# Seven weight loads of a mixture-of-experts stage, asked for behind the landing of its first two token gathers

## The chip, the cores and the metric

One core of a Trainium2 chip runs the kernel. The metric is device time in microseconds from the first to the last instruction of a launch, the median of several launches. Lower is better.

## The reference

One layer of a decoder runs over 512 prompt tokens and 32 sample tokens (544 rows of 1024 floats). A linear recurrence and a short convolution are merged and projected by `w_out`; the result goes through 32 experts, of which each token uses two; a projected per-layer embedding is added at the end. All data are float32.

```python
x = x + (jax.nn.sigmoid(ga) * y_a + jax.nn.sigmoid(gb) * y_b) @ w_out
x = x + hier_moe(rmsnorm(x, g_ffn), w_rg, b_rg, w_re, b_re, w_gate, w_up, w_down)
x = x + jax.nn.sigmoid(rmsnorm(x, g_ple) @ w_ple_gate) * (p @ w_ple_proj)

# hier_moe, for every expert e:
hid = silu(t @ w_gate[e]) * (t @ w_up[e])          # w_gate, w_up: 1024 x 256 per expert
out += combine[:, e] * (hid @ w_down[e])           # w_down: 256 x 1024 per expert
```

Each expert has three matrices of 1 MB (1024 KB), so all experts together are 96 MB, and every one of them is read once.

## The kernel before

The kernel is written engine by engine: each stage is a `Block` with one instruction list for SyncE (`sync`, here SP), GpSimd (POOL), TensorE (PE), ScalarE (ACT) and VectorE (DVE), ordered by semaphores. All engines meet at the end of a block. Four blocks matter, in this order.

1. The mixing block (recurrence, convolution, branch products). It ends near 753 us of the profile.
2. The routing block. PE multiplies by `w_out` token tile by token tile (`project`, L1276) and routes each of the five tiles in the order `ORDER`; DVE chooses the experts and builds `tb`, the table with the rows of each expert. SP first asks for the matrices of experts 1 to 3, then stores the five tiles of new rows to `token_rows` in DRAM (`x1_dram`, L1247), each when it is ready. Then, once all of `w_out` has been multiplied (`wo_ready`), it asks for experts 4 and 5 and for `wpp`, the 1 MB matrix of the embedding projection: seven loads of 1 MB. It ends the block by waiting for the row stores (`x1_out`).
3. The expert block. For each expert POOL gathers its rows, at most `CAP` = 64, from `token_rows` into `xg` (L1564), PE transposes them (`turn`, L1597), multiplies by gate and up (`gate_up`, L1608), transposes the hidden rows (L1631) and multiplies by down (`down`, L1621); ACT and DVE do what lies between, and POOL scatters the result to `expert_rows` (L1573). PE starts with `turn(0)`, `turn(1)`, `gate_up(0)`; then, for each expert e, it does the hidden rows of e, `gate_up(e+1)`, `turn(e+2)` and `down(e)`. The matrices lie in six sets of buffers: expert e uses set e mod 6. So SP asks for gate and up of expert e+6 once `gate_up(e)` is done (`gu_ready`), and for down of e+5 once `down(e-1)` is done (`dn_ready`). The program's list of SP in this block begins with this loop, so the first load that it asks for is that of expert 6. Behind the experts come the two halves of `w_ple_gate` and `g_final`, in the same queue, and then the reads of the expert rows (`load_rows`, L1531). PE ends the block with two products by `wpp` (`ple_proj`, L471), which wait for `pp_loaded`.
4. The last block adds the expert rows, does the gated embedding, normalises and stores.

The loads of SP run in one queue (q1), POOL's gathers and scatters in another (q0), and both on the same 16 DMA engines. The gathers signal `gathered[0]` (experts 0, 2, ...) and `gathered[1]` (experts 1, 3, ...), by 16 each time. A load of an expert is two helper calls:

```python
def load_gate_up(sp, e):
    sp.dma_start(wg[e % 6], ...).then_inc(gu_loaded[e % 6], 16)
    sp.dma_start(wu[e % 6], ...).then_inc(gu_loaded[e % 6], 16)

def load_down(sp, e):
    sp.dma_start(wdn[e % 6], ...).then_inc(dn_loaded[e % 6], 16)
```

Of the kernel before, what the change touches and what calls it, by code (L numbers as in the profile page):

```python
# [26 lines left out]
P = 128  # L27
# [103 lines left out]
def layer(nc, a, o):  # L131
# [73 lines left out]
    with ExitStack() as ctx:  # L205
# [3 lines left out]
        def sem(name):  # L209
            return ctx.enter_context(nc.semaphore(name))  # L210


        W = sb("weights", [P, 2, KT, 512])
        arena = sb("arena", [P, sum(s for _, s in MIX)])
        R, at = {}, 0
        for name, size in MIX:
# [132 lines left out]
        wpp = W_flat[:, 6144:8192].rearrange("p (k n) -> p k n", k=2)  # L349
# [42 lines left out]
        pp_loaded = sem("ple_proj_loaded")  # L392
# [53 lines left out]
        def tok(t):  # L446
            return slice(t * P, t * P + TOK[t])
# [27 lines left out]
        def load_gate_up(sp, e):  # L475

            sp.dma_start(wg[e % 6], a["w_gate"][0, e].rearrange("(p k) n -> p k n", k=KT)).then_inc(gu_loaded[e % 6], 16)
            sp.dma_start(wu[e % 6], a["w_up"][0, e].rearrange("(p k) n -> p k n", k=KT)).then_inc(gu_loaded[e % 6], 16)

        def load_down(sp, e):  # L480
            sp.dma_start(wdn[e % 6], a["w_down"][0, e].rearrange("(p k) n -> p k n", k=2)).then_inc(dn_loaded[e % 6], 16)
# [756 lines left out]
        with nc.Block() as block:  # L1238

            @block.sync  # L1240
            def _(sp):
                for e in (1, 2, 3):
                    load_gate_up(sp, e)
                    load_down(sp, e)
                for i, t in enumerate(ORDER):
                    sp.wait_ge(x1_ready, i + 1)
                    sp.dma_start(x1_dram[tok(t), :], x1[0:TOK[t], t, :]).then_inc(x1_out, 16)  # L1247
                sp.wait_ge(wo_ready, NT)
                for e in (4, 5):
                    load_gate_up(sp, e)  # L1250
                    load_down(sp, e)
                sp.dma_start(wpp, a["w_ple_proj"][0].rearrange("(k p) n -> p k n", p=P)).then_inc(pp_loaded, 16)

                sp.wait_ge(x1_out, 16 * NT)

# [252 lines left out]
        gathered = [sem(f"gathered{i}") for i in range(2)]  # L1508
# [20 lines left out]
        def load_rows(sp, t, landed):  # L1529
            rows = y_dram.rearrange("(k t) d -> t k d", k=2)[tok(t)]  # L1530
            sp.dma_start(yk[t][0:TOK[t]], rows).then_inc(landed, 16)  # L1531

        with nc.Block() as block:

            @block.sync
            def _(sp):
                for e in range(NE - 6):
                    sp.wait_ge(gu_ready, e + 1)
                    load_gate_up(sp, e + 6)
                    if e:  # L1540
                        sp.wait_ge(dn_ready, e)
                        load_down(sp, e + 5)
                sp.wait_ge(dn_ready, NE - 6)
                load_down(sp, NE - 1)
                for c in range(2):
                    sp.wait_ge(dn_ready, NE - 5 + 2 * c)
                    if c:
                        sp.dma_start(gfin, a["g_final"].unsqueeze(0).to_broadcast([P, D])).then_inc(gf_loaded, 16)
                    sp.dma_start(wpg[c], a["w_ple_gate"][0][:, 512 * c:512 * c + 512].rearrange("(k p) n -> p k n", p=P)).then_inc(ple_w, 16)
                for s in range(2):  # L1550
                    sp.wait_ge(y_out[s], 16 * (NE // 2))
                for t in range(NT):
                    load_rows(sp, t, y_in[t])
# [451 lines left out]
```

## Time and profile before

| | us |
|---|---|
| median of three runs | 1222.99 |
| lowest and highest run | 1220.28, 1223.65 |
| the profiled execution, its own time | 1231.61 |
| span of the profiled execution, first to last instruction | 1229.8 |
| PE busy in the span | 1133.2 (92%) |
| DVE, POOL, ACT busy | 641.3, 290.3, 245.9 |

The profiled execution is a single one and took 8.62 us longer than the median. Times in the trace are microseconds from the start of its span. An engine's busy share is a mean over stages with different limits, so the rows of the stage around the change count for more than this table.

### The profile page before, as it was taken

The numbers are of one execution on the slowest core, as the hardware profiler recorded it, in microseconds if no ns is written. First come the engines' busy times: TensorE is split into PE (matmuls) and PEld (weight loads), VectorE is DVE, ScalarE is ACT, GpSimd is POOL, SyncE is SP. The second block draws the span as 40 slices with busy tenths as digits, with TensorE's granted clock in tenths as the row PEclk, the third lists the DMA queues.
The fourth block names the chain that finished last, engine by engine and source line by source line (L and its number), as shares of the span: only waits on it lengthen the run. The fifth ranks groups of instructions, "written<-read, shape, count | busy, mean of one in ns | idle before, by whom it ended". The sixth has DMA issues, their size and how long they took to land. (4 is left out here: it accounts for less than half of the span.)

```text
span 1229.8 us, 15391 instructions
## 1 busy us (share of the span) xinstructions
PE 1133.2 (92%) x5839; PEld 817.8 (67%) x5839; DVE 641.3 (52%) x1279; ACT 245.9 (20%) x446; POOL 290.3 (24%) x242
## 2 busy tenths in 40 slices
PE   4999999999999999899999998898599998887896
PEld 3888888788888877688888884446355554443442
DVE  6356777846477777545535453444234333332655
ACT  3142220104222111341111000111012211112221
POOL 2204221222331113244343440010132221121000
PEclk9999989999999899999999998897699999899998
DMA  6223211321512135222223417303699999997301
GB/s 222 70 71 105 69 35 55 109 86 35 172 39 69 37 108 177 76 70 90 82 69 103 147 49 300 163 35 151 227 386 390 376 383 397 396 399 289 122 34 39
DMA packets 96466, 191.57 MB, mean 156 GB/s; under 512 B 10454, under 2 KB 73766, under 8 KB 84104
## 3 DMA queue, kind: packets, MB, share of 16 engines
q1 hardware_dynamic: 90500, 181.21, 41.0%
q0 software_dynamic: 5440, 8.94, 2.3%
q8 instruction: 48, 0.79, 0.3%
q10 hardware_dynamic: 452, 0.42, 0.1%
q14 instruction: 26, 0.21, 0.1%
HBM read 180.17 MB, written 17.98 MB: 161 GB/s over the span
## 5 line engine op out<-in xcount | busy, mean ns | idle before, releaser
L1093 PE MATMUL ps<-arena,weights 128*128 128x272 f32 x2240 | 535.5, 399 | 6.5 <-DVE arena L765 3.4
L1093 PEld LDWEIGHTS ps<-arena,weights 128*128 128x128 f32 x2240 | 426.6, 192 | 99.5 <-issue 5.1
L583 POOL TENSOR_TENSOR weights<-weights 128x512 f32<-128x512 f32 x160 | 216.7, 1362 | 516.0 <-PE ps L1093 460.1
L1608 PE MATMUL ps<-arena 128*64 128x256 f32 x864 | 108.1, 407 | 16.0 <-DMA arena<-in_w_up 15.9
L1608 PEld LDWEIGHTS ps<-arena 128*64 128x64 f32 x864 | 63.7, 146 | 50.8 <-DMA arena<-in_w_up 17.6
L1686 DVE TENSOR_SCALAR arena<-arena 64x256 f32<-64x256 f32 x32 | 9.1, 286 | 140.5 <-ACT arena L1650 140.5
L1276 PE MATMUL ps<-weights,arena 128*128 128x512 f32 (+1 forms) x160 | 72.0, 653 | 4.2 <-PEq L483 4.2
L627 ACT ACTIVATE arena<-ps 128x272 f32<-128x272 f32 x80 | 31.1, 393 | 219.3 <-PE ps L1093 219.3
L1573 POOL DMA_INDIRECT expert_rows<-arena x32 | 29.3, 914 | 187.1 <-DVE arena L1702 182.1
L771 DVE TENSOR_TENSOR arena<-arena 128x272 f32<-128x272 f32 x40 | 39.8, 996 | 48.7 <-ACT arena L627 48.4
L1863 PE MATMUL ps<-arena 128*128 128x512 f32 (+1 forms) x160 | 63.0, 594 | 1.4 <-DVE arena L1932 1.4
L1276 PEld LDWEIGHTS ps<-weights,arena 128*128 128x128 f32 (+1 forms) x160 | 28.6, 195 | 42.5 <-issue 42.4
L1108 PE MATMUL ps<-weights,arena 128*128 128x256 f32 x256 | 55.6, 379 | 0.0
L1108 PEld LDWEIGHTS ps<-weights,arena 128*128 128x128 f32 x256 | 48.6, 190 | 6.7
L1129 PE MATMUL ps<-arena 128*128 128x64 f32 (+1 forms) x448 | 52.2, 271 | 0.8 <-DVE arena L904 0.8
L1621 PE MATMUL ps<-arena 128*64 128x512 f32 x216 | 52.2, 604 | 0.6 <-DVE arena L1711 0.6
L1129 PEld LDWEIGHTS ps<-arena 128*128 128x128 f32 (+1 forms) x448 | 50.5, 187 | 3.1 <-DVE arena L904 1.2
L1863 PEld LDWEIGHTS ps<-arena 128*128 128x128 f32 (+1 forms) x160 | 25.8, 174 | 36.3 <-issue 36.3
L1597 PEld LDWEIGHTS ps<-ident,arena 64*128 64x128 f32 x256 | 30.6, 200 | 25.2 <-DMA arena<-token_rows,arena 17.9
L1597 PE MATMUL ps<-ident,arena 64*128 64x64 f32 x256 | 35.1, 279 | 12.8 <-DMA arena<-token_rows,arena 11.9
L1650 ACT ACTIVATE arena<-ps,arena 64x256 f32<-64x256 f32 x32 | 15.0, 469 | 156.6 <-PE ps L1608 156.6
L775 DVE TENSOR_TENSOR arena<-ps,arena 128x272 f32<-128x272 f32 x40 | 17.6, 441 | 50.2 <-PE ps L1093 50.2
(244 smaller groups left out, 1184.9 us busy)
## 6 DMA issues: line engine op xcount, KB each, us to landing
weights<-in_w_in SPq DMA_DIRECT2D x36, 1024.0 KB, 5.1
arena<-in_w_gate SPq DMA_DIRECT2D x27, 1024.0 KB, 21.9
arena<-in_w_up SPq DMA_DIRECT2D x27, 1024.0 KB, 28.4
arena<-in_w_down SPq DMA_DIRECT2D x27, 1024.0 KB, 30.5
weights<-in_w_gate SPq DMA_DIRECT2D x5, 1024.0 KB, 24.5
weights<-in_w_up SPq DMA_DIRECT2D x5, 1024.0 KB, 31.7
weights<-in_w_down SPq DMA_DIRECT2D x5, 1024.0 KB, 31.1
arena<-in_x_prompt SPq DMA_DIRECT2D x8, 512.0 KB, 6.2
```

Source lines behind the costliest of these rows:

```text
L583: nc.gpsimd.tensor_tensor(SW[:, i], x, y, op).then_inc(s_ready, 1)
L627: nc.scalar.activation(E[:, 0 if role == "P1" else 1, :], ps[:, b, 0:HF], ACT.Copy).then_inc(freed, 1)
L771: link(v.tensor_tensor(hi0, hi1, E[:, 1, :], ALU.add))
L1093: ins = mm(ps[:, b, 0:HF], w4[:, k, :], x4[:, k, :], start=(k == 0), stop=(k == 3))
L1108: ins = mm(ps[0:TOK[t], b, 256 * u:256 * u + 256], hT[:, k, tok(t)], wv[u][:, k, :], start=(k == 0), stop=(k == KT - 1))
L1129: ins = mm(ps[0:r, b, 64 * c:64 * c + 64], Kl[:, h, c * P:c * P + r], Ql[:, h, 64 * c:64 * c + 64], start=True, stop=True)
L1276: ins = mm(ps[at_half(t, s), b + s, :], m[:, k, tok(t)], W[:, s, k, :], start=(k == 0), stop=(k == KT - 1))
L1573: nc.gpsimd.indirect_dma_start(out=y_dram, out_offset=bass.IndirectOffsetOnAxis(ap=tb[0:CAP, e, 1:2], axis=0), in_=yo[s], in_offset=None, ...
L1597: ins = tr(ps[:, k // 4, (k % 4) * P:(k % 4) * P + CAP], xg[s][0:CAP, k:D:KT], ident[0:CAP, 0:CAP])
L1608: ins = mm(ps[u * UP:u * UP + CAP, 2 + s, 0:DE], xgT[s][:, k, :], w[e % 6][:, k, :], start=(k == 0), stop=(k == KT - 1))
L1621: ins = mm(ps[c * UP:c * UP + CAP, 4 + c, :], hidT[s][:, k, :], wdn[e % 6][:, k, 512 * c:512 * c + 512], start=(k == 0), stop=(k == 1))
L1863: ins = mm(ps[at_half(t, c), b + c, :], h3T[t % 2][:, k, 0:n], wpg[c][:, k, :], start=(k == 0), stop=(k == KT - 1))
```

## The change

In the routing block the seven loads are taken out of SP's list; the wait for `wo_ready` stays. In the expert block SP begins with two new waits, for the landing of gather 0 and of gather 1, then asks for the same seven loads in the same order, and then goes on with its loop. Nothing else differs.

```diff
@@ sync list of the routing block
                     sp.wait_ge(x1_ready, i + 1)
                     sp.dma_start(x1_dram[tok(t), :], x1[0:TOK[t], t, :]).then_inc(x1_out, 16)
                 sp.wait_ge(wo_ready, NT)
-                for e in (4, 5):
-                    load_gate_up(sp, e)
-                    load_down(sp, e)
-                sp.dma_start(wpp, a["w_ple_proj"][0].rearrange("(k p) n -> p k n", p=P)).then_inc(pp_loaded, 16)
 
                 sp.wait_ge(x1_out, 16 * NT)
@@ sync list of the expert block
             def _(sp):
+                for i in range(2):
+                    sp.wait_ge(gathered[i], 16)
+                for e in (4, 5):
+                    load_gate_up(sp, e)
+                    load_down(sp, e)
+                sp.dma_start(wpp, a["w_ple_proj"][0].rearrange("(k p) n -> p k n", p=P)).then_inc(pp_loaded, 16)
                 for e in range(NE - 6):
                     sp.wait_ge(gu_ready, e + 1)
                     load_gate_up(sp, e + 6)
```

## Rows read from the trace of the kernel before

**Rows 1.** The page: the chain that ended last, and DMA in 40 slices.

```profile
DMA  6223211321512135222223417303699999997301
GB/s 222 70 71 105 69 35 55 109 86 35 172 39 69 37 108 177 76 70 90 82 69 103 147 49 300 163 35 151 227 386 390 376 383 397 396 399 289 122 34 39
...
PE 6%; DVE 1%; ACT 0%; issue 0%
```

**Rows 2.** Three stretches: width, busy us per engine, PE clock, DMA share, GB/s.

```profile
848.60:870.00 21.40, 9.71 (x46) 8.21 (x44) 9.78 (x51) 2.53 (x6) 3.84 (x4) 0.56 0.98 379
870.00:890.00 20.00, 16.42 (x98) 9.81 (x98) 4.75 (x10) 1.88 (x4) 3.89 (x4) 0.70 0.41 141
890.00:1120.00 230.00, 210.04 (x1472) 119.75 (x1472) 82.93 (x176) 44.94 (x88) 54.34 (x58) 0.97 1.02 389
```

**Rows 3.** Waits from 860 to 1140 us: total us, times, longest.

```profile
PE ps L1608 <- DMA arena<-in_w_up: 15.9, 9, 2.7
PE ps L1597 <- DMA arena<-token_rows,arena: 11.9, 7, 9.6
...
PE ps L1608 <- DMA weights<-in_w_up: 1.6, 1, 1.6
```

**Rows 4.** Timeline of PE, 860 to 1140 us: start, us, what, idle before it.

```profile
860.52 0.64 PE L1327 MATMUL ps<-arena,ones 128*128 128x32 f32 x2
870.78 1.15 PE L1597 MATMUL ps<-ident,arena 64*128 64x64 f32 x8 [9.62 <-DMA arena<-token_rows,arena]
...
890.59 3.67 PE L1608 MATMUL ps<-arena 128*64 128x256 f32 x32
...
904.35 3.67 PE L1608 MATMUL ps<-arena 128*64 128x256 f32 x32
...
1002.98 3.67 PE L1608 MATMUL ps<-arena 128*64 128x256 f32 x32
...
1012.87 3.67 PE L1608 MATMUL ps<-arena 128*64 128x256 f32 x32 [2.46 <-DMA arena<-in_w_up]
...
1118.13 3.67 PE L1608 MATMUL ps<-arena 128*64 128x256 f32 x32 [1.89 <-DMA arena<-in_w_up]
...
1126.68 7.13 PE L471 MATMUL ps<-weights,arena 128*128 128x512 f32 x16
```

**Rows 5.** Timeline of SP's DMA issues, 848 to 1140 us.

```profile
848.27 0.32 SPq L1247 DMA_DIRECT2D token_rows<-arena  x1
848.63 0.44 SPq L477 DMA_DIRECT2D arena<-in_w_gate  x1
...
852.45 0.65 SPq L1252 DMA_DIRECT2D weights<-in_w_ple_proj  x1
879.86 0.33 SPq L477 DMA_DIRECT2D arena<-in_w_gate  x1
...
1133.95 2.83 SPq L1531 DMA_DIRECT2D arena<-expert_rows  x5
```

**Rows 6.** Timeline of POOL: the gathers of experts 0, 1 and 2.

```profile
863.61 0.96 POOL L1564 DMA_INDIRECT arena<-token_rows,arena  x1 [10.32 <-issue]
864.88 0.96 POOL L1564 DMA_INDIRECT arena<-token_rows,arena  x1 [0.30 <-issue]
872.70 0.94 POOL L1564 DMA_INDIRECT arena<-token_rows,arena  x1 [6.87 <-PE ps L1597]
```

**Rows 7.** DMA issues at 863.61, 872.70, 879.86, 852.45, 848.27: us to landing.

```profile
arena<-token_rows,arena POOLq DMA_INDIRECT x1, 7.1
...
arena<-token_rows,arena POOLq DMA_INDIRECT x1, 3.3
...
arena<-in_w_gate SPq DMA_DIRECT2D x1, 1024.0 KB, 4.9
...
weights<-in_w_ple_proj SPq DMA_DIRECT2D x1, 1024.0 KB, 19.2
...
token_rows<-arena SPq DMA_DIRECT2D x1, 512.0 KB
```

**Rows 8.** Stretches of 2 us while the seven loads run.

```profile
854.00:856.00 2.00, 2.00 (x10) 1.93 (x10) 1.69 (x12) 0.00 (x0) 0.00 (x0) 0.50 0.98 411
856.00:858.00 2.00, 1.74 (x7) 1.14 (x5) 1.70 (x12) 0.68 (x3) 0.00 (x0) 0.50 1.06 443
```

**Rows 9.** The page: the packets of POOL's DMA queue.

```profile
q0 software_dynamic: 5440, 8.94, 2.3%
```

## The prediction

> **What bounds the kernel now.** I read the page first. The chain that ended last is of no help: its shares, 6% of PE and 1% of DVE, cover only the tail behind the experts [rows 1]. The DMA line says where to look. The 30th to the 36th of its 40 slices, from about 892 to 1107 us, stand at 9 tenths or more, at 376 to 399 GB/s, and the slice just before them stands at 6 [rows 1]. So the second view is a table of three stretches. Between 848.6 and 870 us DMA is busy for 0.98 of the time: there the seven loads run. Between 870 and 890 us it is busy for only 0.41, at 141 GB/s. From 890 to 1120 us it is full, at 389 GB/s [rows 2]. The reader is to see a hole of about 12 us (20 x 0.59) in front of 230 us in which the DMA engines have no time left.
>
> The third view, the waits, asks whether PE feels that full stretch. It does: nine waits for the gate and up matrices in one buffer, 15.9 us together, and one of 1.6 us in the other [rows 3]. The timeline of PE says when. The rows of L1608 are the gate and up products of the experts in turn; those at 890.59, 904.35, 1002.98, 1012.87 and 1118.13 us are of experts 2, 4, 18, 19 and 31. From expert 2 to expert 18 PE takes (1002.98 - 890.59) / 16 = 7.02 us each. From 19 to 31 it takes (1118.13 - 1012.87) / 12 = 8.77 us each, and these begin with waits for weights [rows 4]. An expert moves 3 x 1.049 MB of weights and two transfers of POOL's, each about 8.94 MB / 64 = 0.14 MB [rows 9], in all 3.43 MB. In 8.77 us that is 391 GB/s, which is the rate of the full stretch. So the second half of the experts is paced by DMA. Undelayed, expert 31 would begin at 1002.98 + 13 x 7.02 = 1094.3 us; it begins at 1118.13 us, 23.8 us later [rows 4]. What follows (the product by `wpp` at 1126.68 us, the reads of the expert rows at 1133.95 us) hangs on that last expert [rows 4, 5].
>
> **What the change takes out.** The seven issues, from 848.63 to 853.10 us, leave the routing block [rows 5]. SP has nothing else to do there, and its last row store is queued ahead of them at 848.27 us, so the end of the block gains nothing from it. What is gained is a free DMA for the two gathers. Gather 0 is issued at 863.61 us and lands 7.1 us later, at 870.7; PE, idle since 861.2, starts at 870.78 us [rows 4, 6, 7]. Gather 2 is issued at 872.70 us, when the hole has opened, and lands in 3.3 us [rows 6, 7]. Take 3.3 us for gathers 0 and 1 too: they land at 866.9 and 868.2 us, and PE starts 3.8 us sooner. The lower end of this gain is nothing (7.1 us stays); I take 3.3 because it is the same transfer, of the same size, in an empty queue.
>
> **What it adds.** Two waits at the head of SP's list. Behind them stand only the seven loads and then the load of expert 6, which comes after the first gate and up product: 879.86 us before [rows 5], 3.8 us sooner now, about 876. SP's issuing took 4.47 us and would now run from 868.2 to 872.7 us, so it is done in time and delays no issue by itself. On POOL and PE nothing new is waited for.
>
> **What it moves, and the sum.** The seven loads are 7.34 MB. They were moved while nobody else wanted much of the DMA engines; now they begin at 868.2 us and fill the hole and more. I count bytes from one stretch to the next. Before, by 890 us DMA had moved 21.4 x 379 + 20 x 141, that is 8.11 + 2.82 = 10.93 MB since 848.6 us [rows 2]. Of these, 0.52 MB are the last row store and 0.28 MB gathers 0 and 1, which stay ahead of the loads in the changed kernel [rows 7, 9]. The other 10.13 MB have to be moved after gather 1 has landed, and only then does the changed kernel stand where the old one stood at 890 us. A lone 1 MB load lands 4.9 us after its issue [rows 7], of which 1.049 MB / 389 GB/s = 2.7 us are data; the other 2.2 us are start and finish, of which I give half to the start. So data flow from 868.2 + 1.1 = 869.3 us. From then on there is always a load queued: the first of expert 6 is asked for at about 876 us, long before the seven are through. At the sustained 389 GB/s the 10.13 MB take 26.0 us and are through at 895.3 us, where the kernel before had them at 890. The full stretch begins 5.3 us late, moves the same bytes in the same order, and so ends 5.3 us late. PE's 3.8 us are not subtracted: PE reaches the point at which it waits for weights some experts sooner and waits there.
>
> Bounds. With no start time at all (868.2) the sum is +4.2 us, with all 2.2 us +6.4. At 379 GB/s, the mean of the stretch in which the seven ran before, it is 26.7 us and +6.0; at 443 GB/s, the better of two 2 us slices of that stretch [rows 8], 22.9 us and +2.2. I take 389, because the moved loads now run with gathers beside them and weights queued behind, as in the long stretch.
>
> Costed at nothing: the matrices of experts 4 and 5, of which the last now lands near 890 us, are wanted only from 904.35 - 3.8 = 900.5 us (expert 4) and one expert later (expert 5) [rows 4]; if that cover were gone, PE would wait early, where it has time to make up. `wpp`, which landed at 852.45 + 19.2 = 871.65 us, now lands near 890 and is wanted at 1126.68 us [rows 4, 5, 7]. PE's granted clock was 0.56 in the routing tail and 0.70 in the hole [rows 2], on the lower of its levels for much of it, and 0.97 in the full stretch; a slower product in the first experts is covered by the same slack. What follows the last expert is queued behind the same weights and moves with them.
>
> Result: 5.3 us on the median of 1222.99, 1228.3 us. The profiled execution took 1231.61 us around a span of 1229.8; the same sum gives it 1236.9.
>
> **The rivals.** First, *the moved bytes flow at the peak*. If the 10.13 MB run at the 443 GB/s of one slice [rows 8], the shift is +2.2 us and the time 1225.2. For it: for 4 us, from 854 to 858, DMA moved 411 and 443 GB/s. Against it: the stretch as a whole made 379 and the long one 389 [rows 2]. The Trainium skill, "DMA: Bandwidth & Descriptors", section "Bandwidth", puts the ceiling of one core's transfers at 435 GB/s and says that large transfers come near it with the other core of the pair idle. By that rule the shift would be 869.3 + 23.3 - 890 = +2.6 us and the time 1225.6; the trace bears it out in short slices and not over any long stretch. Chance 16%.
>
> Second, *PE and not DMA sets the end*, so that the 3.8 us are kept: 1219.2 us, faster. It takes a launch without profiling in which weights are never late. The point from which it decides: DMA would have to make up the 23.8 us by which the last expert is late, the 3.8 and the 5.3, in all 33 us of the 228 us from 890 to 1118. That is 389 x 228 / 195 = 455 GB/s, more than the best slice shows. The median launch is 8.6 us shorter than the profiled one, not 33. Chance 9%.
>
> Third, *the gathers land no sooner* (the change doesn't do what it is written to do there). If gather 1 keeps 7.1 us, the loads begin at 872.0, data flow from 873.1, and the full stretch begins at 899.1 us: +9.1, 1232.1 us. For it: both gathers come straight behind the end of a block, and 7.1 us is near what the transfers of a full queue take. Against it: the 3.3 us of gather 2. Chance 9%.
>
> **How the numbers follow.** The forecast as summed has 66%; its own range, from the bounds +4.2 and +6.4 and about 1.7 us of spread to either side (half of the 3.4 us between the runs), is 1225.5 to 1231.1. About 0.3%, or 3.7 us, is what a measurement of this kernel can tell from no change, so its limits are 1219.3 and 1226.7. The first rival falls within them, the third outside on the slow side, the second just outside on the fast side. Of the forecast's 66% I put 4 under 1226.7. That makes faster 9%, same 16 + 4 = 20%, slower 62 + 9 = 71%. The range 1224 to 1232 leaves out the second rival and about half of the third and of the lower edge.
>
> **What the changed profile would show.** Right: PE's first transposes of the expert block start near 867 us and no longer 870.78; the seven issues stand at about 868 to 873 us; the DMA share of 870 to 890 us rises from 0.41 to about 1; the waits of L1608 for weights grow from 17.5 us together to about 17.5 + 5.3 + 3.8 = 27 and begin several experts before expert 19; expert 31 begins near 1123.4 us. Wrong: expert 31 at or before 1118 us, or no more waits for weights than before (then DMA was not the bound), or first transposes still near 870.8 us (then the gathers had not been held up by the loads), or the byte count at a rate over 420 GB/s from 869 to 895 us (then the moved loads cost less than the sum says).

## The result, and the profile after

The changed kernel is slower. Over 15 launches of each its median is 1231.82 us against 1223.65 us, and the ratio of the times is 1.0063 with a 95% interval of 1.0038 to 1.0088. On 1222.99 us that is 7.7 us more, with 4.6 and 10.8 as the ends of the interval. The forecast was 5.3 us more and the range 1224 to 1232.

The page of the profile of the changed kernel, DMA in 40 slices:

```profile
DMA  6223211330512145222222518200999999997301
GB/s 222 70 71 105 69 35 57 108 102 28 165 36 69 44 120 169 90 77 69 79 92 69 193 69 330 85 18 26 362 382 376 386 396 398 393 398 275 123 34 39
```

The 29th slice, which stood at 6 [rows 1], stands at 9: the full stretch begins earlier on the clock of the trace, and the two slices ahead of it are emptier. The same three stretches as in [rows 2], width, busy us per engine, PE clock, DMA share, GB/s:

```profile
848.60:870.00 21.40, 12.52 (x63) 8.27 (x62) 6.35 (x29) 1.35 (x5) 5.80 (x6) 0.54 0.41 136
870.00:890.00 20.00, 18.83 (x130) 11.12 (x132) 6.99 (x16) 3.33 (x7) 2.98 (x4) 0.91 1.01 388
890.00:1120.00 230.00, 202.99 (x1392) 114.94 (x1389) 79.11 (x168) 42.81 (x84) 51.35 (x55) 0.96 1.01 388
```

The first two have changed places: 0.98 and 0.41 have become 0.41 and 1.01. The third is as full as before.

One thing has to be cleared away before any time of this trace is compared with one of before. Its span is 1230.0 us, next to the 1229.8 of before, although the launches put the two kernels 7.7 us apart. The timeline of SP in the changed kernel shows why:

```profile
841.48 0.32 SPq L1247 DMA_DIRECT2D token_rows<-arena  x1
861.15 0.34 SPq L477 DMA_DIRECT2D arena<-in_w_gate  x1
...
864.33 0.49 SPq L1538 DMA_DIRECT2D weights<-in_w_ple_proj  x1
869.30 0.34 SPq L477 DMA_DIRECT2D arena<-in_w_gate  x1
```

The last row store stands at 841.48 us and not at 848.27 [rows 5], 6.79 us sooner, and up to there nothing of the change has run. The lead grows in steps through the mixing block; from 400 to 500 us, for instance, PE's granted clock was 0.95 of its higher level, 2.4 GHz, in the execution of before and is 1.00 in this one. So I count from the last row store. From it to the gate and up product of expert 31 took 1118.13 - 848.27 = 269.9 us before. The changed kernel, timeline of PE:

```profile
859.89 1.14 PE L1599 MATMUL ps<-ident,arena 64*128 64x64 f32 x8 [5.51 <-DMA arena<-token_rows,arena]
...
965.81 3.67 PE L1610 MATMUL ps<-arena 128*64 128x256 f32 x32 [1.36 <-DMA arena<-in_w_up]
...
1118.32 3.67 PE L1610 MATMUL ps<-arena 128*64 128x256 f32 x32 [1.88 <-DMA arena<-in_w_up]
```

It takes 1118.32 - 841.48 = 276.8 us now: 7.0 us more, which is what the launches show. PE's first transposes come 18.4 us after the last row store instead of 22.5, so 4.1 us sooner; the first gate and up product that waits for weights is that of expert 14 (965.81 us) and no longer that of expert 19. What follows expert 31 is as long as before: 1230.0 - 1118.32 = 111.7 us, and before 1229.8 - 1118.13 = 111.7.

The waits of the changed kernel (us in all, times, longest):

```profile
PE ps L1610 <- DMA arena<-in_w_up: 22.1, 13, 3.8
...
PE ps L1599 <- DMA arena<-token_rows,arena: 6.5, 3, 5.5
...
PE ps L1610 <- DMA weights<-in_w_up: 3.5, 2, 1.8
```

The waits for gathers fell from 11.9 to 6.5 us and those for weights grew from 17.5 to 25.6 us [rows 3]. That is the exchange that the change makes. The gathers of the changed kernel, by the DMA issues: gather 0, and below it gather 2, which is now issued beside the seven loads:

```profile
arena<-token_rows,arena POOLq DMA_INDIRECT x1, 3.0
...
arena<-token_rows,arena POOLq DMA_INDIRECT x1, 9.0
```

Gather 0 lands in 3.0 us instead of 7.1, gather 2 in 9.0 instead of 3.3 [rows 7].

### The profile page after: what moved, and what is told of

It is laid out like the page before. It is cut to its first block and busy times, and to the rows that moved or that the text cites. A ratio compares the mean times of both kernels' runs of the same rounds, so it can differ in the third digit from the quotient of the medians.

```text
span 1230.0 us, 15393 instructions
## 1 busy us (share of the span) xinstructions
PE 1129.3 (92%) x5839; PEld 813.2 (66%) x5839; DVE 641.4 (52%) x1279; ACT 245.8 (20%) x446; POOL 290.7 (24%) x242
## 5 line engine op out<-in xcount | busy, mean ns | idle before, releaser
L1599 PEld LDWEIGHTS ps<-ident,arena 64*128 64x128 f32 x256 | 30.6, 200 | 19.9 <-DMA arena<-token_rows,arena 11.5
```

The source lines that it names most:

```text
L1599: ins = tr(ps[:, k // 4, (k % 4) * P:(k % 4) * P + CAP], xg[s][0:CAP, k:D:KT], ident[0:CAP, 0:CAP])
```

## The experiments

The theory, called backlog below: the full DMA stretch can begin only when the bytes asked for behind the gathers are through, its length is given by the bytes that remain, and its end moves with its beginning. The first rival, called collisions, says that what costs is gathers and table writes running under full load, however many loads were moved. The second says that PE's start, 4 us sooner or later, is worth something by itself. Each kernel was profiled and timed beside the kernel before; stretches from the last row store to expert 31's product come from the profile, so from one execution each, ratios from 12 launches of it against 23 or 35 of before. The stretches have a spread of their own: from the last row store to the issue of gather 0 it took 15.35 us in the changed kernel and 14.70 us in the last kernel below, though the two run the same code up to there, and 14.7 to 15.5 us over all of them. A difference of less than about 0.8 us between two stretches is therefore not read as an effect.

**How many loads stand behind the gathers.** Four kernels split the seven loads: some stay in the routing block, the rest stands behind the two waits.

Against the changed kernel, with four:

```diff
                 sp.wait_ge(wo_ready, NT)
+                load_gate_up(sp, 4)
+                load_down(sp, 4)
...
                 for i in range(2):
                     sp.wait_ge(gathered[i], 16)
-                for e in (4, 5):
-                    load_gate_up(sp, e)
-                    load_down(sp, e)
+                load_gate_up(sp, 5)
+                load_down(sp, 5)
                 sp.dma_start(wpp, ...)
```

With three, the gate matrix of expert 5 goes to the routing block too, with two its up matrix as well. With six, only `wpp` is in the routing block. The texts set off below were written before each kernel ran.

Six:

> Six loads behind the gathers, the projection's matrix back in the routing block. Backlog theory (the full DMA stretch begins when the bytes asked for behind the gathers are through, and its end moves with its beginning): one load of 1.049 MB less at 389 GB/s is 2.7 us less than the changed kernel, so expert 31's product begins 276.8 - 2.7 = 274.1 us after the last row store (before: 269.9, changed: 276.8) and the time is about 4 us over before. Rival 'collisions' (what costs is that gathers and route-table writes now run under full load, whatever the number of loads): no change from the changed kernel, 276 to 277 us.

Four:

> Four loads behind the gathers, the three of expert 4 in the routing block. Backlog theory: the three early loads are through by about 859 us of the old trace, before the gathers are issued, the late four follow at 869.3, so the 10.13 MB of the forecast shrink to 6.98 MB, through at 887.2 instead of 890: 2.8 us under before by the forecast's sum; if the 1.7 us by which the changed kernel went beyond that sum are there too, about 1 us under. Expert 31's product 267 to 269 us after the last row store. Rival 'collisions': as slow as the changed kernel, about 276 us.

Three:

> Three loads behind the gathers (up and down of expert 5, the projection's matrix), four in the routing block, the table writes where they were. Backlog theory: one load less behind the gathers than with four (2.7 us less), of which a hole of about 2 us before expert 7's matrices can be asked for takes most back: between the 268.2 us of four and the 267.1 of two, about 267.3 us from the last row store to expert 31's product (before 269.9), the time 1 to 3 us under before. If fewer loads behind the gathers always meant more: it would lie well under both only with no hole, at 265.5.

Two:

> Two loads behind the gathers (down of expert 5 and the projection's matrix), five in the routing block. Backlog theory: DMA is again without work for some 4 to 5 us while the first two experts' products run, because expert 6 and 7 can't be asked for sooner, but all of it comes 3.8 us sooner, with the gathers: about 3.5 us under before, expert 31's product about 266 us after the last row store. Rival 'collisions': gathers 2 and 3 run beside few loads, so between before and changed, 270 to 273. Rival 'the gathers gain nothing': 270.

| loads behind the gathers | last row store to expert 31's product, us | against before, us | ratio of the times, 95% interval |
|---|---|---|---|
| 0 (before) | 269.9 | | |
| 2 | 1113.68 - 846.62 = 267.1 | -2.8 | 0.9994 (0.9968 to 1.0020) |
| 3 | 1099.88 - 834.18 = 265.7 | -4.2 | 1.0001 (0.9974 to 1.0029) |
| 4 | 1105.86 - 837.71 = 268.2 | -1.7 | 0.9983 (0.9964 to 1.0003) |
| 6 | 1112.03 - 838.39 = 273.6 | +3.8 | 1.0043 (1.0021 to 1.0065) |
| 7 (changed) | 276.8 | +7.0 | 1.0063 (1.0038 to 1.0088) |

From seven loads to three every load less is worth 2.5 to 3.2 us; counted from the issue of gather 0 instead, which takes out the spread named above, it is 1.9 to 3.0 us. 1.049 MB at 389 GB/s are 2.7 us. Collisions would have left all rows near 276 us, so as the main cause that rival falls. With two loads the stretch is longer again than with three. Part of the reason is in the second of these rows: the 20 us from 21.7 us after the last row store, with three loads and with two.

```profile
855.88:875.88 20.00, 18.08 (x130) 10.33 (x126) 6.20 (x14) 3.42 (x7) 4.05 (x5) 0.94 1.02 389
```

```profile
868.32:888.32 20.00, 18.08 (x113) 10.28 (x110) 4.79 (x11) 2.48 (x5) 4.17 (x5) 0.78 0.84 311
```

With three, DMA is full throughout; with two, a hole has come back: 0.16 of 20 us, or 3.2 us. But the two executions differ in one thing more, PE's granted clock, 0.94 of 2.4 GHz with three and 0.78 with two, where PE was longer at its lower level, 1.2 GHz; in both it had waited 5.4 us for gather 0 just before. SP can ask for expert 7 only when the product of expert 1 is done. That first issue, with three loads and with two:

```profile
866.25 0.33 SPq L477 DMA_DIRECT2D arena<-in_w_gate  x1
```

```profile
882.08 0.33 SPq L477 DMA_DIRECT2D arena<-in_w_gate  x1
```

It comes 32.1 us after the last row store with three loads and 35.5 us with two (35.5 with four and with seven, 32.1 with six). One load more fills 2.7 us of a 3.2 us hole, and asking 3.4 us sooner would, by estimate, close it as well. So how much of the step from two to three is the load and how much the clock of that execution is not shown, nor is it that three is the best split. I had expected some of the hole with three as well, and 267.3 us; it was 265.7, near the 265.5 that was written down for no hole, so that expectation missed. With two I had expected about 266 and got 267.1. As for time, the splits with two, three and four loads can't be told from before by these launches: the 4.2 us that the profiled execution of three is ahead would be 0.34%, and its interval ends at 0.26% faster. That execution is the fastest of its twelve, 1214.04 us against a median of 1220.80. All three are better than the changed kernel.

**Without the two waits.** The seven loads at the head of the expert block, beside the gathers.

```diff
-                for i in range(2):
-                    sp.wait_ge(gathered[i], 16)
                 for e in (4, 5):
```

> The seven loads at the head of the expert block, without the two waits, so beside gathers 0 and 1. Backlog theory: data flow some 4.6 us sooner than in the changed kernel, less 0.7 us for the gathers beside them: about 3.5 to 4 us under the changed kernel, 272.9 to 273.4 us from the last row store to expert 31's product, while PE starts about 4 us later than in the changed kernel, as in before. If PE's early start were worth anything by itself: no better than the changed kernel, 276.8 or more.

```profile
854.39 0.34 SPq L477 DMA_DIRECT2D arena<-in_w_gate  x1
```

```profile
863.63 1.14 PE L1598 MATMUL ps<-ident,arena 64*128 64x64 f32 x8 [11.20 <-DMA arena<-token_rows,arena]
...
1112.69 3.67 PE L1609 MATMUL ps<-arena 128*64 128x256 f32 x32 [0.93 <-DMA arena<-in_w_up]
```

These are the first issue of SP and two rows of PE. The last row store is at 840.19 us. The loads start 14.2 us after it (changed: 19.7), PE 23.4 us after it (changed: 18.4), and expert 31's product 272.5 us after it (changed: 276.8). PE starts 5 us later and the last expert comes 4.3 us sooner (5.7 and 3.7 us, counted from the issue of gather 0). The end follows the loads and not PE's start, so the second rival falls: no worth of PE's early start can be seen in the changed kernel. By these stretches the waits cost 4.3 us, and the other 2.6 us come from leaving the routing block (3.7 and 3.3, counted from gather 0). The ratio is 1.0031 (1.0007 to 1.0054); its interval overlaps with that of the changed kernel, so the launches alone do not show the gain.

**The last tile's table writes.** The forecast's sum gave 5.3 us and the trace shows 7.0. POOL writes the records of the last token tile, 256 of 16 bytes, into a route table in DRAM by two indirect transfers (`keep_slots`), issued behind gather 2. In the changed kernel these run beside the moved loads, where before they ran in the hole. One kernel leaves them out, one issues them behind the last scatter, and a third does the latter in the kernel before, as the control.

```diff
                 for e in range(3):
                     gather(e)
-                keep_slots(ORDER[NT - 1])
                 for e in range(NE):
                     if e + 3 < NE:
                         gather(e + 3)
                     scatter(e)
+                keep_slots(ORDER[NT - 1])
                 pool.wait_ge(rec_out, 16 * 2 * NT)
```

The kernel without them lacks the added line and waits for 16 * 2 * (NT - 1).

> The changed kernel without the last tile's two writes into the route table, which POOL issues between gathers 2 and 3 and which now run beside the seven loads (left out: those 256 records of 16 bytes; only the path for overfull experts reads them). If what lies beyond the forecast's sum (7.0 instead of 5.3 us) is these writes under full load, where DMA fell to 330 GB/s from 866 to 874 us: 1.2 to 1.7 us under the changed kernel, expert 31's product about 275.3 us after the last row store instead of 276.8. If it is the long stretch's own rate or scatter: 276 to 278, no change.

> The changed kernel with those two table writes issued behind the last scatter, where DMA has time left. The same as without them up to expert 31's product (275.3 us after the last row store if the writes cost, 276.8 if not), and at the end nothing lost, since SP still issues its reads of the expert rows when the writes land: from 0 to 1.7 us under the changed kernel.

> The kernel before with the table writes behind the last scatter, the control. There they ran in the DMA's hole between 872 and 880 us, so nothing is gained: 269.9 us from the last row store to expert 31's product, the time within 1 us of before. If the time grows by 1 us or more, the writes at the end are not free.

Left out: 1117.91 - 841.35 = 276.6 us. At the end: 1118.99 - 842.35 = 276.6 us. Both are the changed kernel's 276.8 within 0.3 us. By the bytes that DMA had moved up to 41.6 us after the last row store, 8.70 and 8.72 MB against 8.56, the writes under load cost some 0.4 us (0.16 MB at 389 GB/s). The 1.2 to 1.7 us of this explanation are not there, so it falls. The control keeps its stretch (1108.53 - 838.77 = 269.8) but not its end. Its rows of PE behind the last expert:

```profile
1117.07 7.13 PE L471 MATMUL ps<-weights,arena 128*128 128x512 f32 x16
1132.58 3.78 PE L471 MATMUL ps<-weights,arena 128*128 128x512 f32 x4 [8.38 <-PEq L1533]
```

PE waits 8.38 us for the end of the block, where before it waited 3.87, and from expert 31's product to the end of the span it is 117.5 us instead of 111.7; in the changed kernel with the writes at the end it is 118.8. In these executions the writes at the end are not free; there my expectation was wrong. The launches of the control alone, whose interval holds no change, do not show it. Ratios: left out 1.0025 (0.9996 to 1.0053), at the end 1.0075 (1.0040 to 1.0110), the control 1.0025 (0.9994 to 1.0055). The same move with four loads behind the gathers was to be the fastest:

> Four loads behind the gathers, three in the routing block, and the table writes at the end: the version that the theory says is the fastest so far. Expert 31's product 266.5 to 268 us after the last row store (before 269.9, four loads alone 268.2), the time 2 to 3.5 us under before.

Its stretch is 1106.37 - 839.17 = 267.2 us, 1.0 us under four loads alone, of which 0.5 us lie ahead of gather 0. Its end is as long as the control's (1223.6 - 1106.37 = 117.2 us), and the ratio is 1.0014 (0.9983 to 1.0045), so the 2 to 3.5 us that it was to save did not come.

**Gathers 2 and 3 beside the loads.** What is left to look at for the 1.7 us is the rate. The changed kernel, slices of 4 us from 4 us after the first of the seven issues:

```profile
865.15:869.15 4.00, 4.00 (x24) 2.17 (x20) 0.00 (x0) 0.00 (x0) 1.15 (x2) 0.60 1.02 342
869.15:873.15 4.00, 2.08 (x12) 1.25 (x12) 1.53 (x4) 0.94 (x2) 0.00 (x0) 0.82 1.02 324
873.15:877.15 4.00, 4.00 (x29) 2.39 (x25) 0.00 (x0) 0.18 (x1) 0.00 (x0) 0.75 1.01 418
```

The engines are full, but in two slices they move 342 and 324 GB/s. Without the table writes it is 352 and 342 GB/s, so these are not the main cause. The next kernel cuts gathers 2 and 3 to one row at most (left out: the rows of experts 2 and 3).

```diff
-                    pool.reg_add(bound, zero, T - 1)
+                    pool.reg_add(bound, zero, 0 if e in (2, 3) else T - 1)
```

> The changed kernel with gathers 2 and 3 cut to at most one row by their bound (left out: the rows of experts 2 and 3, so their results are of other rows). In the changed kernel these two gathers run beside the moved loads, where DMA moved only 324 to 342 GB/s for 8 us, and that without the table writes too. If gathers under load cost more than their bytes: the slices from 4 to 12 us after the first of the seven issues rise to 400 GB/s or more and expert 31's product comes 1.3 to 2 us sooner, 274.8 to 275.5 us after the last row store (changed 276.8). If only their bytes count: 0.28 MB, 0.7 us, 276.1. If the slump has nothing to do with them: the slices stay at 340.

Its slices of the same place:

```profile
866.38:870.38 4.00, 3.07 (x24) 1.63 (x20) 0.34 (x2) 0.85 (x2) 1.11 (x2) 0.86 1.02 417
870.38:874.38 4.00, 3.01 (x26) 2.09 (x28) 1.19 (x3) 0.09 (x1) 0.00 (x0) 1.00 1.02 414
874.38:878.38 4.00, 4.00 (x27) 2.00 (x24) 1.85 (x5) 0.96 (x3) 0.00 (x0) 1.00 1.01 426
```

The slump is gone: it comes from the two gathers. In 8 us DMA moves (75 + 90) x 4 us, or 0.66 MB, more, although 0.28 MB of rows are left out. The stretch is 1116.15 - 843.36 = 272.8 us, 4.0 us less than in the changed kernel and more than I had expected. Of these 4.0, 0.65 us are that its loads start 19.0 and not 19.7 us after the last row store, 0.7 us are the bytes left out, and the 0.66 MB at 389 GB/s are 1.7 us, those of the rows left out not counted. That leaves about 1 us that I can't place. So collisions, out as the main cause, are a part of the price: without these two gathers 3.4 of the 7.0 us go (4.0 less 0.65), 0.7 of them as bytes left out. The forecast had not left collisions out, since its 389 GB/s is the mean of a stretch with gathers and scatters in it. The ratio is 1.0041 (1.0016 to 1.0066), on the changed kernel's side of the middle but with overlapping intervals.

## Why the prediction was right

The sign, the mechanism and the place were right, and the size was 1.7 us short of the trace (5.3 against 7.0 us). The interval of the launches, 4.6 to 10.8 us, holds both.

*What bounds the kernel.* That DMA paces the second half of the experts is shown by the kernel without the two waits: PE 5 us later, end 4.3 us sooner.

*What the change takes out.* The 3.3 us for a gather in an empty queue were 3.0, and PE started 4.1 us sooner against a forecast of 3.8. The rival by which the gathers land no sooner is out.

*What it moves.* The issues were forecast at 868.2 us, 19.9 us after the last row store, and came 19.7 after it. PE's gain wasn't subtracted, and it wasn't kept. The waits for weights were to grow to about 27 us and grew to 25.6; they were to begin several experts before expert 19 and begin at expert 14. What was costed at nothing cost nothing: no gate and up product before that of expert 14 waits for weights, and the product by `wpp` follows expert 31 at once, at 1126.87 us.

*The step that was mis-sized* is mainly the rate of the moved bytes. By 41.6 us after the last row store, where the full stretch of before begins, DMA had moved, by the DMA view of that stretch, 10.89 MB before and 8.56 MB in the changed kernel, the store's first 0.3 us left out:

```profile
DMA packets 2059, 10.89 MB, mean 264 GB/s; under 512 B 472, under 2 KB 472, under 8 KB 992
```

```profile
DMA packets 1734, 8.56 MB, mean 207 GB/s; under 512 B 435, under 2 KB 435, under 8 KB 947
```

That is 2.33 MB too little, 6.0 us at 389 GB/s, where the sum had 5.3. The first 2 us behind the first issue and the rest of this time in the changed kernel:

```profile
861.15:863.15 2.00, 1.24 (x10) 1.15 (x12) 0.70 (x2) 0.00 (x0) 1.04 (x2) 0.50 0.44 90
863.15:883.08 19.93, 18.01 (x112) 10.32 (x112) 4.96 (x11) 2.47 (x5) 4.20 (x5) 0.78 1.01 380
```

Of the 0.7 us, 0.2 are the start: by 863.15 us 0.18 MB are moved, and the sum, with data flowing from 21.0 us after the last row store, had 0.26 MB by then. The sum drew its start time from a load called lone, though the next load was issued 0.37 us behind that one. The other 0.5 us are the rate, 380 and not 389 GB/s. That is what the slump leaves: a mean over a stretch with one gather for each 8.77 us was taken for a place with two gathers within 4 us. The prediction's bound at 379 GB/s, +6.0 us, is what this part came to.

The last 1.0 us is not explained. At expert 31's product the changed kernel has moved 100.01 MB since the store and the one before 99.67, so 0.34 MB more were under way or done behind that load, 0.9 us. But 99.67 is the lowest of all profiled executions with every gather; the ten others lie from 99.76 to 100.20 MB, the control, whose stretch is that of before, at 99.89. So it isn't shown that this part belongs to the change and not to the one execution of before.

*The rivals.* The moved bytes did not flow at the peak. The slices near 420 GB/s do occur, as before, but the gathers pull the mean down to that of the long stretch, 386 GB/s from 863.2 to 888.5 us. Where the forecast put a rate near 435 GB/s beside this rival, the Trainium skill, "DMA: Bandwidth & Descriptors", section "Bandwidth", gives 425 GB/s for a transfer of 16 MB issued from GpSimd, with the other core of the pair idle. The trace comes near that only in slices of a few us away from gathers, 414 to 426 GB/s in the kernel with two gathers emptied, and makes 389 over the long stretch. The rival by which PE sets the end and its 3.8 us are kept is out with the sign: the changed kernel is slower, and its waits for weights grew.

What stays open: the last 1.0 us of the changed kernel, about 1 us of the effect of the gathers, and whether the split with three loads behind the gathers really beats the kernel before. Its profile is 4.2 us ahead in the stretch, with PE at a higher granted clock than in those of two and of four, and its launches show nothing of it.

## What to carry to other kernels

In front of a stretch in which the DMA engines are full, an idle microsecond of theirs can be worth a microsecond of the kernel, and one of TensorE's nothing: here 6.0 us of missing bytes went with 7.0 us of time, although TensorE started 4.1 us sooner. So count which bytes each place can take before moving a load to make room for a small transfer. Where a short urgent transfer meets a long queue, a split is worth a try: leave ahead of it as many loads as are through by then, and put behind it only as many as fill the engines until the next buffers come free. Here the splits with two to four loads behind the gathers were 1.7 to 4.2 us ahead of before in the profile and not apart from it in the launches. Compare two traces from the last event that the change can't have moved, and look at the granted clock of both; here the two spans differed by 0.2 us while the stage differed by 7.0.

## What the runs showed of the hardware that was not expected

Two indirect gathers of 0.14 MB each, beside 1 MB loads, pulled the rate of full DMA engines from 414 to 417 GB/s down to 324 to 342 for 8 us. Two writes of together 256 records of 16 bytes hardly did (352 and 342 GB/s without them).

In all three profiled kernels that had the two table writes as GpSimd's last work, the block ended late. In the control GpSimd had issued the second by 1122.15 us, the writes landed 4.1 us after their issue, SP waited 4.6 us for the others, and PE went on at 1132.58 us, 10.4 us behind the issue. In the other two it was 10.2 and 10.3 us. Whether the end of the transfers or GpSimd's own end holds the block was not tried.
